# Two weight buffers at other byte offsets modulo 256, and three small tables moved

**Trace summary.** One profiled execution on the slowest core, in us unless ns is written; L12 is line 12 of the kernel. 1 busy time (PEld: TensorE's weight loads), 2 busy tenths in 40 slices (PEclk: granted clock), 3 DMA queues, 4 the chain that ended last, 5 costly groups with the idle time before them and its releaser, 6 DMA issues.

```text
span 1667.5 us, 25270 instructions
## 1 busy us (share of the span) xinstructions
PE 1602.7 (96%) x9346; PEld 1316.8 (79%) x9346; DVE 876.2 (53%) x1584; ACT 768.8 (46%) x1280; POOL 839.5 (50%) x622
## 2 busy tenths in 40 slices
PE   7999999999999999999999999999999999999999
PEld 6876678787667778777898899887877789889987
DVE  7427564403766367666664056524676666306640
ACT  4445552535545254656553255432555555225531
POOL 3533306442431434535874588545344686458843
PEclk9999999999999989999999999999999999999999
DMA  7222113222220322212222322234121222232222
GB/s 279 102 77 72 58 43 135 89 90 77 73 62 23 115 75 84 71 38 97 97 97 74 123 101 101 91 111 128 58 77 52 76 101 93 90 107 101 101 102 87
DMA packets 27171, 151.26 MB, mean 91 GB/s; under 512 B 3920, under 2 KB 4176, under 8 KB 13200
## 3 DMA queue, kind: packets, MB, share of 16 engines
q1 hardware_dynamic: 23968, 142.78, 24.9%
q10 hardware_dynamic: 3120, 7.36, 1.2%
HBM read 143.18 MB, written 2.10 MB: 87 GB/s over the span
## 4 chain that ended last, share of the span: by engine, by line
PE 53%; issue 24%; POOL 16%; DMA 3%; DVE 3%; ACT 2%; POOLq 0%; ACTq 0%; SPq 0%; DVEq 0%
PE ring L662 32%; POOL w_lo L642 11%; PE scores L662 11%; PE outs L662 2%; POOL w_lo L598 2%; PE outs L734 2%; DMA w_stage<-in_up 2%; PE scores L714 1%; PE ring L714 1%; ACT w_hi L1636 1%; PE ring L743 1%; DMA xt<-in_x 1%; PE scores L743 1%; PE ring L757 1%; POOL last_l L605 1%
## 5 line engine op out<-in xcount | busy, mean ns | idle before, releaser
L642 POOL TENSOR_TENSOR w_lo<-w_stage,w_hi 128x258 fp32r<-128x258 f32 (+5 forms) x460 | 575.1, 1281 | 787.7 <-ACT w_hi L1250 574.7
L662 PE MATMUL ring<-xh,w_lo 128*128 128x512 f32 x1008 | 403.5, 400 | 35.5 <-DVE w_lo L1741 10.9
L662 PE MATMUL ring<-xh,w_hi 128*128 128x512 f32 x1008 | 398.7, 396 | 0.0
L662 PE MATMUL ring<-xl,w_hi 128*128 128x512 f32 x1008 | 397.5, 394 | 0.0
L662 PEld LDWEIGHTS ring<-xh,w_lo 128*128 128x128 f32 x1008 | 191.4, 190 | 89.9 <-issue 23.4
L662 PEld LDWEIGHTS ring<-xh,w_hi 128*128 128x128 f32 x1008 | 191.1, 190 | 41.3
L662 PEld LDWEIGHTS ring<-xl,w_hi 128*128 128x128 f32 x1008 | 191.4, 190 | 39.3
L1250 ACT ACTIVATE w_hi<-w_stage 128x2064 fp32r<-128x2064 f32 (+2 forms) x83 | 123.7, 1506 | 74.4 <-PE ring L662 64.3
L1629 ACT ACTIVATE w_hi<-w_stage 128x1408 fp32r<-128x1408 f32 (+1 forms) x54 | 86.1, 1595 | 140.9 <-PE ring L662 83.1
L1652 ACT ACTIVATE g<-ring,convw 128x512 f32<-128x512 f32 x88 | 67.3, 775 | 78.9 <-DVE ring L2238 49.7
L598 POOL TENSOR_TENSOR w_lo<-w_stage,w_hi 128x2048 fp32r<-128x2048 f32 x18 | 84.1, 4674 | 12.9 <-ACT w_hi L1636 12.9
(11 more groups left out here) (358 smaller groups left out, 3526.4 us busy)
## 6 DMA issues: line engine op xcount, KB each, us to landing
w_stage<-in_mixed SPq DMA_DIRECT2D x62, 1032.0 KB, 4.8
w_stage<-in_up SPq DMA_DIRECT2D x44, 1024.0 KB, 4.9
w_stage<-in_down SPq DMA_DIRECT2D x32, 704.0 KB, 4.0
xt<-in_x ACTq DMA_DIRECT2D x4, 512.0 KB, 11.6
g<-q SPq DMA_DIRECT2D x16, 128.0 KB, 2.3
out_t<-xt ACTq DMA_DIRECT2D x8, 256.0 KB, 2.0
mem_f<-in_mem SPq DMA_DIRECT2D x1, 1024.0 KB, 9.7
bias_r<-in_relb SPq DMA_DIRECT2D x1, 1024.0 KB, 17.1
```

The source lines that it names most:

```text
L642: ins = nc.gpsimd.tensor_tensor(w_lo[:, slot, cols], source[:, cols], w_hi[:, slot, cols].bitcast(F32), ALU.subtract)
L662: ins = nc.tensor.matmul(o, lhs, rhs, start=start, stop=stop, skip_group_check=True)
```

**Starting point.**

- median of 3 runs: 1671.9 us (1668.38 to 1675.36)
- the profiled execution's own time: 1669.27 us
- its span: 1667.5 us
- TensorE matmul (PE) busy: 1602.7 us, 96%, 9346 instructions
- TensorE weight load (PEld) busy: 1316.8 us, 79%, 9346 instructions
- VectorE (DVE) busy: 876.2 us, 53%
- ScalarE (ACT) busy: 768.8 us, 46%
- GpSimd (POOL) busy: 839.5 us, 50%
- granted TensorE clock, mean: 0.99

**Computes.**

```python
def _layer(x, mem, positions, w_in, ...):
    proj = x @ w_in                       # 1024 channels in
    ...                                   # four kinds of attention
    y = gated @ w_out
    return _layer_norm(alpha * x + y, ln_gain, ln_bias)

def second_block(x, ...):
    for l in range(DEPTH):
        h = rmsnorm(x, norm1[l])
        p = h @ w_in[l]
        ...                               # Fourier mix and windowed attention
        x = x + mix @ w_o[l]
        h = rmsnorm(x, norm2[l])
        up = dwconv_centred(h @ w_up[l], conv_w[l], conv_b[l])
        gate, val = up[..., :D_FF], up[..., D_FF:]
        x = x + (jax.nn.silu(gate) * val) @ w_down[l]
```

**Patch.** The slot pitch of `w_hi` and `w_lo` falls from 8448 to 8320 bytes, and the buffers begin at 0 modulo 256. So slot 0 of both begins at 0 and slot 1 at 128. `w_stage`, which is packed right behind the last slot of `w_hi`, begins at 192 (slot 0) and 0 (slot 1). The gap between the slots is now too small for the tables: they move to the gap between `w_stage` and `w_lo`. `xt` begins at 192 modulo 256 instead of 0; `xh` and all tiles behind it keep their offsets modulo 256. No instruction is added, removed or put in another order.

```diff
 SLOT = 2 * 2 * 516
-PITCH = SLOT + 48
+PITCH = SLOT + 16
 LINES = 256
-W_PHASE = 192
+W_PHASE = 0
...
         w_hi = place("w_hi", [P, 2, PITCH], F32R, phase=W_PHASE)
-        pad = at[0] - 4 * (PITCH + PITCH - SLOT)
         w_stage = place("w_stage", [P, 2, SLOT], F32, at[0] - 4 * (PITCH - SLOT))
         at[0] += 4 * (2 * SLOT - (PITCH - SLOT))
+        pad = at[0]
         w_lo = place("w_lo", [P, 2, PITCH], F32R, phase=W_PHASE)
```

**After the run.** Change in run time: +0.61%.

The changed kernel takes 1681.09 us (median of 8 runs, 1679.55 to 1689.82), the kernel before 1672.7 us (8 runs, 1667.51 to 1675.36). The ratio is 1.0061, with a 95% interval of 1.0042 to 1.0079: slower by 8.4 us between the medians, by about 10 us from the ratio.

What follows compares the result with a forecast made beforehand. The prediction took the kernel to be bound by TensorE, matmuls filling 96% of the span. Its sum was 1671.9 + 0, or 1671 us, with 1657 to 1688 as the range.

Steps and rivals of the forecast that it cites:

- the offset was priced at 0: TensorE's weight loads: 188 ns each from 192, 0 and 64 modulo 256, hidden behind the matmul before, so term 0.
- The allowance: Matmuls of 512 columns: 2 or 3 ns each over some 4,500, about 10 us, in either direction, for engines sharing memory.
- The rival: Slower side: 3,024 `xh`-kind matmuls go from 400 to 409 ns, 27 us more, 1699 us; slower by over 0.5%: 0.23.
- TensorE's waits for GpSimd and VectorE: Waits for `w_lo` (12.1 us) and VectorE's first half (10.9 us); a changed split pace moves 1 or 2 us.
- the small tables: Tables moved to another gap: said to cost nothing in either place.

**Why the prediction was wrong.**

**The main cause.** TensorE runs its matmuls back to back here, and their spacing from start to start goes with one difference: the byte at which the rows of the loaded operand (mostly the weights) begin, minus the byte at which the rows of the streamed operand (mostly the activations) begin, modulo 256. With 512 columns a matmul takes 226.7 ns at a difference of 0, 232.3 at 128, 233.3 at 64, and at 192 mostly 228.9, in some stretches 233.3. With 256 columns it takes 120 ns at 0, about 119 to 120 at 128, and either 113.3 or 117.8 at 64 and 192. The activations begin at 0, so the change took the two weight slots from a difference of 192 to 0 and 128.

It was shown in three ways. With the two offsets exchanged between the slots, the 226.7 and 232.3 ns changed slots. With only the streamed `xh` and `xl` moved, to 192, the same slot of weights ran at 113 ns with them and at 120 with `t_hi`, which had stayed at 0, in the same round. With slot 0 alone moved to 0, and the landing buffer `w_stage` and the input `xt` left at their offsets, the loops slowed to 119.7 ns as in the full change, and the kernel took 1675.1 us against 1670.6 (ratio 1.0021, 1.0004 to 1.0039).

**Where the time went.** The two profiled executions are 13.5 us apart. The 18 rounds of the feed-forward loops took 388.8 us in place of 379.2, 9.5 more. The spacing accounts for this: 864 products of 256 columns with the weights, 5.0 ns more each (4.3 us); 648 with the sums of weight blocks, 4.1 ns more (2.7 us); 864 products of 512 columns on slot 1, 3.0 ns more (2.6 us). The 384 products in which the weights stream took 2.0 us more, the down projections 1.4 us (what slot 1 loses less what slot 0 gains), the 512-column products with `xh` and `xl` outside the loops 1.2 us, and all else 0.6 us less. Lying across these shares is the clock: the changed run had 37.9 us at the lower of the two levels, half speed, the run before 34.8, which makes some 1.5 us; in the rounds it is 1.7 us, and as much less waiting makes up for it.

That 1.5 us belongs to this pair of executions, not to the change. Over all recorded runs both kernels have a mean granted clock of 0.988, and span times clock gives 1660 us against 1649: at equal clock the change costs about 11 us, an estimate.

**The step that failed: the offset was priced at 0.** The prediction compared mean durations of weight loads at 192, 0 and 64 (188 ns each), found them equal and hidden behind the matmul, and concluded that the offset has no price. A load's duration was the wrong measure. After the change loads on slot 0 in the loops take 191 ns, but each matmul starts 5 ns later. The distance between starts, which overlapped durations do not show, was the row to read. It was also the wrong comparison: the loads at 0 were of `xh` against weights that streamed from 192, the loads at 64 were of sums against `xh` at 0. The difference is 64 in both, and 192 for the weights' own loads; both values belong to the good ones for 256 columns. None of the compared rows had a difference of 0 or 128, the two that the change made. A price of 0 for differences never looked at was no reading but a gap.

**The allowance had the right size by luck.** The prediction allowed 2 or 3 ns on some 4,500 matmuls of 512 columns, about 10 us, in either direction, for other engines that use the memory at the same time, and then centred on 0. The measured change is +0.61%, about 10 us, but most of it comes from elsewhere: with 512 columns there was a gain on one slot (2.2 ns) and a larger loss on the other (3.4 ns), and the larger part is the 256-column products, which the allowance left out. For them 0 and 128 are both worse than 192, and the 5 ns are 4% of the spacing.

**The rival named the cause and mis-sized it.** The prediction's way to the slower side was that the offsets set the weight reads "against the other engines' writes or against the moving operand". The second half is what the runs showed. Its price, 3,024 matmuls from 400 to 409 ns, 27 us, came from the mean duration of the `mix_h` group, and that mean has nothing to do with offsets: the group stayed at 409 ns after the change. Before, 6 of its 128 matmuls ran wholly or partly at the lower clock level, like this one, and without them the mean is 401 and the median of the group 394:

```profile
726.70 0.63 PE L662 MATMUL ring<-mix_h,w_lo 128*128 128x512 f32 x1
```

**Right:** TensorE's waits for GpSimd and VectorE (12.1 and 10.9 us before, 10.3 and 11.0 after) and the small tables play no part. With tables and `w_stage` moved, slot 0 left at 192 and slot 1 at 0, the kernel took 1671.8 us, ratio 1.0008 (0.9993 to 1.0022).

**What the slots share.** By itself slot 0 at 0 costs 0.21%, so slot 1 at 128, together with the moves that go with it, has the remaining 0.4%, by subtraction. The parts do not simply add, because at a difference of 192 or 64 the same products run in either of two patterns, and what ran before them has a part in which. The products with the sums, which begin at 64 and never moved, ran at 113.7 ns before and at 117.8 behind weights at 0, but at 113.4 behind weights at 128. With slot 0 at 0 and slot 1 at 192 the 512-column products of slot 1 take 232.9 ns in the loops and 228.9 in the down projections. With slot 0 left at 192 and slot 1 at 0 the gain of 2.2 ns on slot 1 was eaten by that, 117.8 ns on slot 0 instead of 114.8, and the time stayed. That a stream simply keeps the pattern in which it arrives is not so: in that same kernel the sums, behind weights at 117.8 ns, ran at 113.9.

**What stays open.** Why a difference of the starts sets the spacing was not shown. That two reads of the memory meet is a guess. Nor is it known what makes the stream take one pattern and not the other at 64 and 192. Only offsets modulo 256 were told apart. Both slots at 0 was not tried, and `xt`, whose offset the change moved as well, was never moved alone; its price can only be small, since the spacing accounts for the difference.

**What to carry to other kernels.**

Where TensorE is bound by back-to-back matmuls, read the distance between their starts, per slot and per shape, and not their durations or those of the weight loads. Treat the offsets of the weight rows and of the streamed rows modulo 256 as one quantity; in this kernel the best one differed by shape (0 for 512 columns, 192 or 64 for 256), and a change is to be judged on all shapes that use the slot. Before pricing an offset at nothing, ask whether any row of the profile has that very difference. Before taking a mean duration for the price of something, ask whether a few of its matmuls ran at the lower clock. And compare layouts at equal clock: single executions of the kernel before went from 1667 us at a mean clock of 0.990 to 1677 at 0.982.

**What the runs showed of the hardware.**

In this kernel's float32r products the spacing of back-to-back matmuls varies by 3% with 512 columns (226.7 to 233.3 ns) and by 6% with 256 (113.3 to 120 ns) through byte offsets alone. The Trainium skill, "TensorE: Matmul & The Clock Gate", section "Step-by-step: what each phase is for", says that TensorE has two independent read ports and that loading the next weights takes no read bandwidth from the running matmul. These runs measured no bandwidth, but they show that for float32r the two operands are not without effect on each other: 113 against 120 ns, with the weights in one place and only the start of the streamed operand different. The Trainium skill, "SBUF — State Buffer", section "Operand start alignment", asks only for a multiple of the element size and says that its runs timed nothing; all offsets here are legal and their times differ by up to 1.5%.

The granted clock differed between layouts too. Over all runs its mean was 0.988 for the kernel before (32 runs, 0.982 to 0.990) and 0.988 for the change (8 runs, 0.983 to 0.990), but 0.983 with slot 0 at 128 and slot 1 at 0, and 0.984 with both at 128 (4 runs each, 0.981 to 0.986). With the slots at 192 and 64 it was 0.986 (4 runs), which is within what the kernel before has too. Two stretches hold most of it. Their rows (busy us of each engine, then the granted clock before the last two columns), the kernel before and then the one with slot 0 at 128 and slot 1 at 0:

```profile
640.00:800.00 160.00, 151.60 (x1019) 123.77 (x1016) 105.81 (x219) 93.27 (x190) 80.00 (x95) 0.98 0.19 67
1225.00:1280.00 55.00, 51.96 (x361) 41.48 (x359) 37.45 (x77) 32.16 (x67) 18.61 (x23) 0.97 0.17 59
```

```profile
640.00:800.00 160.00, 152.47 (x1008) 124.39 (x1007) 102.00 (x217) 91.77 (x189) 72.22 (x92) 0.95 0.19 67
1225.00:1280.00 55.00, 50.37 (x391) 40.81 (x390) 35.45 (x85) 29.34 (x69) 18.39 (x26) 0.88 0.16 57
```

The first holds the Fourier mix of the second stack's first layer, the second the same part of its other layer. TensorE's matmuls fill 95% of the first before the change, and 99% of the 425 us between the two. Why these layouts lost more of the clock there was not settled; the change itself shows no such loss.
